# A decoder step on eight cores: one high-half buffer traded for a seventh slot for landed weight chunks

### What is the reference?

```python
def hybrid_layer(x, mem_k, mem_v, s_gla, s_hgrn, conv_buf, lb, p):
    h = rmsnorm(x, p['norm_mix_g'])
    z = h @ p['w_in']                       # q, k, v, gates of both token mixers
    ...                                      # chunked GLA and HGRN2, gated merge
    x = x + (o_mix @ p['w_out']).astype(x.dtype)
    hx = rmsnorm(x, p['norm_xattn_g'])
    mq = (hx @ p['w_mem_q']).reshape(B, L, MEM_HEADS, MEM_DH)
    ...                                      # softmax attention over 256 memory rows
    x = x + (mo @ p['w_mem_o']).astype(x.dtype)
    hf_ = rmsnorm(x, p['norm_ffn_g'])
    u = hf_ @ p['w_ffn_up']
    ...                                      # causal convolution of width 3, silu, product
    x = x + (act @ p['w_ffn_down']).astype(x.dtype)
```

### What does the change do?

The ring of raw slots gets a seventh slot, and the FFN's ring with its four extra slots an eleventh; the high-half buffers become three. The memory in use stays the same. ScalarE's copy of a split chunk now waits until the third split chunk before it is done, not the fourth. The chunk at which the longer ring begins (`start` in `slots()`) is the first FFN chunk rounded up to a multiple of the ring: 228 with six slots, 224 with seven.

```diff
-NRAW = 6
-NRAW_FFN = 10
+NRAW = 7
+NRAW_FFN = 11
 NCONST = 14
-NHIGH = 4
+NHIGH = 3
 LEAD = 3
```

### Where does the old version spend its time?

One profiled execution on the slowest core, in us unless ns is written; L12 is line 12 of the kernel. 1 busy time (PEld: TensorE's weight loads), 2 busy tenths in 40 slices (PEclk: granted clock), 3 DMA queues, 4 the chain that ended last, 5 costly groups with the idle time before them and its releaser, 6 DMA issues.

```text
span 1409.5 us, 17037 instructions; the slowest of 8 cores (1400.2 to 1409.5 us)
## 1 busy us (share of the span) xinstructions
PE 1269.4 (90%) x6894; PEld 933.5 (66%) x6894; DVE 1018.0 (72%) x1100; ACT 815.3 (58%) x866; POOL 22.7 (2%) x42
## 2 busy tenths in 40 slices
PE   4999999799999999899999999898598898987766
PEld 1566977587797979789898777575354445455332
DVE  6464685857868687786777666555589898888776
ACT  3344654555677777755544655454455656556665
POOL 0000000000000000000000000100000000000000
PEclk9998999888999999999999999988799988988999
DMA  9956666857878686967867986986999999999994
GB/s 285 333 181 222 222 219 219 289 172 259 304 250 285 238 272 229 297 227 259 277 229 262 320 300 222 303 317 220 305 352 342 340 347 333 347 324 342 343 342 181
DMA packets 57429, 391.44 MB, mean 278 GB/s; under 512 B 6988, under 2 KB 7984, under 8 KB 12608
## 3 DMA queue, kind: packets, MB, share of 16 engines
q1 hardware_dynamic: 53192, 373.90, 77.3%
q0 software_dynamic: 4160, 16.45, 3.8%
HBM read 385.46 MB, written 4.87 MB: 277 GB/s over the span
## 4 chain that ended last, share of the span: by engine, by line
PE 60%; DMA 16%; DVE 14%; ACT 6%; issue 3%; DVEq 0%; SPq 0%; ACTq 0%
DMA raw<-in_w_rest 13%; DVE wL L1427 10%; PE B L772 8%; PE B L769 8%; PE B L792 6%; PE B L793 5%; PE B L796 5%; ACT wH L1108 4%; PE B L820 3%; PE B L821 3%; PE B L830 3%; PE B L869 3%; DMA raw<-in_w_heads 2%; PE B L847 2%; PE B L907 2%
## 5 line engine op out<-in xcount | busy, mean ns | idle before, releaser
L1427 DVE TENSOR_TENSOR wL<-raw,wH 128x2048 fp32r<-128x2048 f32 (+1 forms) x336 | 758.8, 2277 | 241.6 <-ACT wH L1108 241.1
L1108 ACT ACTIVATE wH<-raw 128x2048 fp32r<-128x2048 f32 (+1 forms) x336 | 633.0, 1899 | 206.2 <-DMA raw<-in_w_rest 87.3
L769 PE MATMUL B<-wH,XA 128*84 128x512 f32 (+1 forms) x692 | 204.5, 420 | 15.4 <-ACT wH L1108 10.3
L772 PE MATMUL B<-wL,XA 128*84 128x512 f32 (+1 forms) x692 | 201.5, 416 | 15.1 <-DVE wL L1427 14.6
L772 PEld LDWEIGHTS B<-wL,XA 128*84 128x84 f32 x692 | 109.0, 162 | 85.0 <-DVE wL L1427 31.3
L769 PEld LDWEIGHTS B<-wH,XA 128*84 128x84 f32 x692 | 104.9, 161 | 70.2 <-issue 19.0
L792 PE MATMUL B<-hH,wH 128*128 128x264 f32 x384 | 100.6, 297 | 0.0
L793 PE MATMUL B<-hL,wH 128*128 128x264 f32 x384 | 98.6, 293 | 0.0
L907 PEld LDWEIGHTS B<-stack,Z 84*128 84x128 f32 x428 | 59.7, 208 | 38.1 <-ACT Z L1108 19.8
L907 PE MATMUL B<-stack,Z 84*128 84x42 f32 x428 | 59.4, 292 | 23.8 <-ACT Z L1108 14.0
L792 PEld LDWEIGHTS B<-hH,wH 128*128 128x128 f32 x384 | 75.8, 197 | 2.0 <-issue 1.4
(11 more groups left out here) (280 smaller groups left out, 1644.5 us busy)
## 6 DMA issues: line engine op xcount, KB each, us to landing
raw<-in_w_rest SPq DMA_DIRECT2D x187, 1024.0 KB, 17.3
raw<-in_w_heads SPq DMA_DIRECT2D x160, 1024.0 KB, 7.2
raw<-in_w_rest SPq DMA_DIRECT2D x8, 768.0 KB, 22.2
xa<-in_xa SPq DMA_DIRECT2D x1, 2112.0 KB, 12.0
gtok<-in_xtok POOLq DMA_DIRECT2D x1, 2048.0 KB, 15.3
s0g<-in_s_gla POOLq DMA_DIRECT2D x4, 512.0 KB, 7.7
out_gla_s<-s0g POOLq DMA_DIRECT2D x4, 512.0 KB, 4.0
mem<-in_mem POOLq DMA_DIRECT2D x4, 512.0 KB, 11.3
```

The lines of the kernel that those rows point to most:

```text
L769: pe.matmul(dst, X[:, q * QK + k, :], wh[:, k, :], start=(q == 0 and k == 0), stop=False)
L772: mm = pe.matmul(dst, X[:, q * QK + k, :], wl[:, k, :], start=False, stop=(st["last"] and k == QK - 1))
L1108: return act.activation(dst, src, ACT.Copy, scale=scale)
L1427: return dve.tensor_tensor(dst, x, y, op)
```

### What were the times without the change?

| what | before |
|---|---|
| median of 3 runs (lowest to highest) | 1423.0 us (1418.53 to 1528.81) |
| profiled execution, its own time | 1411.32 us |
| its span on the slowest core (all cores) | 1409.5 us (1400.2 to 1409.5) |
| TensorE / VectorE / ScalarE busy | 90% / 72% / 58% |
| DMA | 391.44 MB, mean 278 GB/s |
| chain that ended last | PE 60%, DMA 16%, DVE 14%, ACT 6% |
| raw chunk, issue to landing (`in_w_heads` / `in_w_rest`) | 7.2 / 17.3 us |

### What did the forecast say?

It took TensorE to set the pace up to about 1000 us and DMA to bound the FFN. The seventh slot's -9 us and the three buffers' +10 us gave a net of about 0: 1422 us, range 1400 to 1448.

### Did it help?

Slower: a run takes 2.6% more time than it did.

| | before | after |
|---|---|---|
| median of 4 runs | 1421.76 us | 1464.91 us |
| profiled execution, its own time | 1411.32 us | 1461.29 us |
| its spans by core | 1400.2 to 1409.5 us | 1436.7 to 1459.5 us |
| chain that ended last | PE 60%, DMA 16%, DVE 14%, ACT 6% | PE 58%, DVE 17%, DMA 13%, ACT 8% |

The ratio is 1.0261, with a 95% interval of 1.0202 to 1.0319. The kernel is slower, and the time lies above the range that was given. The slowest core after is core 5.

A forecast was written before the change was run, and what follows sets the result against it.

The forecast's parts named there:

- the range that was given: Whole kernel: 1400 to 1448 us, around a forecast of 1422 us.
- The size of the buffers' loss: Mixer and memory stretches: three high buffers delay splits and cost TensorE +10 us, an estimate.
- two to three exposures: Mixer and memory stretches: TensorE fully waits out a copy and a subtraction, 1.9 + 2.3 us, two to three times.
- the two chunks left ready run out: Mixer and memory stretches: delayed splits cost TensorE only if ready chunks end before a copy and subtraction, 1.9 + 2.3 us.
- The rival: ScalarE's queue: delayed splits push back copies, TensorE loses 1.9 us at 24 key tiles, 46 us; about 1460 us; chance 0.17.
- The row on such waits with four buffers: Profile before: ScalarE waited 34.2 us in 12 times for the end of a key tile; such waits become more frequent.
- The seventh slot's gain: Before the FFN: about 6 us unused DMA time recovered, 3.1 us from one more chunk in flight; -9 us at the end.
- That three buffers do in the FFN: FFN: chunks are worked off as they land, so three high buffers should do.

### Why the prediction missed

**Outcome and cause.** Giving up the fourth high buffer, one of those that take ScalarE's copy of a landed chunk, makes the loss: with that alone the kernel took 1460.63 us, ratio 1.0241, and with the whole change 1464.91 us, ratio 1.0261. The cause is what stands behind a split that waits. With three buffers and splits three chunks ahead, the split at step i can't start before TensorE is done with chunk i. In ScalarE's queue it stands ahead of small work that TensorE needs one or two chunks later; and VectorE's subtraction, which needs the split, stands ahead of such work in VectorE's queue. ScalarE's waits for TensorE ahead of a split rose from 75.2 to 298.5 us on core 3. All but about 8 us of the median core's 42 are there by the end of chunk 119, in the mixers. With some of the awaited work put ahead of the split, and still three buffers, the kernel took 1436.34 us, ratio 1.0117; with four buffers the same order gave nothing (1.0013).

The Trainium skill says in "Trainium Architecture — The Big Picture" (Inside one NeuronCore) that each engine has its own instruction stream and that engines synchronize only through semaphores. The trace agrees: ScalarE's copies of mixed tokens waited for no engine at chunk 60, and yet started 2.1 us after TensorE had turned to the next chunk instead of 0.2, because the split ahead of them in their own stream had waited.

**The size of the buffers' loss: the failed step.** The prediction counted two to three exposures of a copy and a subtraction (4.2 us), 10 us in all, and charged them only where "the two chunks left ready run out". That was the wrong wait. On core 3 the high half of a mixer chunk was ready 7.1 us (median) before TensorE's first matmul on it after the change, 9.5 us before it, and never less than 0.9 us. For low halves TensorE waited 3.8 us in two waits, 2.8 us before (core 3, 60 to 600 us). What came late was the other work behind the split: in the same stretch the waits for mixed tokens (`AX`) rose from 5.2 to 12.1 us and those for decay sums (`cum`) from 5.7 to 12.5. The stretch from chunk 7 to 119 grew by 32.2 us (517.6 to 549.8, medians), with three buffers alone by 27.4. Half of that is idle time of TensorE: 32.2 us for 16.2, with three buffers alone 31.1.

**The other half was not in the sum at all: the clock.** TensorE's busy time in that stretch grew from 501.6 to 518.5 us for the same matmuls, with three buffers alone to 514.1. By the trace's clock records the array ran at half speed, 1.2 of 2.4 GHz, for 54.6 us of that stretch before, for 88.8 after, and for 81.9 with three buffers alone (medians). One case: behind a wait of 2.70 us where there had been one of 0.83, the granted clock of the next 12 us was 0.65 instead of 0.79. With some of the awaited work put ahead of the split the time at half speed is 61.4 us, idle time 22.6 and busy time 505.0 us. The Trainium skill, "TensorE: Matmul & The Clock Gate" (Part 1), says that the gate goes by how busy TensorE has been of late; by that, idle time is paid for a second time. The traces agree: three buffers alone added 14.9 us of idle time and 12.5 us of busy time. The whole change's 16.0 and 16.9 us are not a clean case, as two of its cores also had more than 110 us at 0.81 of full speed there.

**The rival.** The prediction's own rival had the mechanism, delayed splits that push back what stands behind them, and named a time of about 1460 us. That the time is so near is luck, as its place and its price were wrong: it charged 1.9 us at each of 24 key tiles, and on core 3 the run of key tiles and values from chunk 75 to 87 lost nothing. The large steps lie where a group of heads hands over, with results that TensorE needs at once, and the clock is in it nowhere. It deserved to be the main case. The row on such waits with four buffers, 12 for key tiles with 34.2 us in all, was read as a count of waits, and what stands behind each wait in the queue was not looked at.

**The seventh slot's gain: a head start as predicted, nothing at the end.** The prediction gave the seventh slot 9 us: the FFN's extra slots fill about five chunks earlier, and what that puts ahead reaches the end. They did fill earlier: the first needs chunk 216 done and not 221, which on core 3 was at 1008 us, and from 1010 us on the DMA share is 0.99. At the end of chunk 223, 131.7 MB were left to move where 133.4 were before (133.2 with three buffers alone), 1.7 MB or, at 337 GB/s, 5 us ahead rather than 9 (medians). But 350 us later 15.1 MB were left with the change, 15.4 before and 14.9 with three buffers alone. The mean rate in between was (131.7 - 15.1) / 350 = 333 GB/s, against 337 before and 338 with three buffers alone. So the head start was given back through a lower rate, and the step that failed here is that it reaches the end. Why the rate was lower, at a share of DMA of 1.00 in both, isn't settled.

**That three buffers do in the FFN** was right: from the end of chunk 223 to the last, the cores took 401 us before, 401 us with the change and 400 us with three buffers alone (medians).

**What stays open.** With some of the awaited work ahead of the split the loss was only about halved (ratio 1.012 to 1.013, from 1.024 to 1.026). That the rest is of the same kind is argued from the trace and was not tried: at chunk 60 TensorE still waited 3.23 us for VectorE's part of the mixed tokens, which stood behind a subtraction and the next group's decays, although ScalarE's copies were through in time. Some 5 us arise between the memory keys and the end of the attention, and were not looked into. The slowest core after, core 5, had a lower clock still in the mixers (0.77 in 400 to 500 us, against 0.98 before). Part of that is the 122 us at 0.81 of full speed that it and, with 112 us, core 4 had there; why those two cores were hit isn't known.

### What carries over to other kernels?

A buffer count also sets which event an in-order engine blocks on. Before one is given up, write down for each queue what stands behind the instruction that waits for the buffer, and who needs it how soon; a wait that costs its own engine nothing can stop another one. Follow it through the next engine too: a late split made VectorE's subtraction late, and with it what stood behind that. Then part of the cost can be avoided: put the short, awaited work ahead of the long split, on every engine that has it. Here that gave back about half of a loss of 2.4%. Letting the wait refer to an older chunk, with splits two chunks ahead instead of three, is the other way, but it had its own price: 23 us in the FFN, with three buffers as with four, and in the mixers 9 us more idle time with four buffers.

When TensorE sets the pace, each us of new idle time should be counted at one and a half to two times if the clock falls behind such waits. In the mixers three buffers alone added 14.9 us of idle and 12.5 of busy time, and with the awaited work ahead of the split 6.4 and 3.4.

### What did the runs show of the hardware?

More waits of a few us came with a lower clock: with three buffers alone, 15 us more idle time in the mixers came with 27 us more at half speed (81.9 for 54.6) and 12.5 us more busy time for the same matmuls. Behind one wait of 2.70 us the granted clock of the next 12 us was 0.65, and behind one of 0.83 us at the same place 0.79.

Beside full and half speed the clock records have a level of 0.81. In the profile after it stands on cores 4 and 5 alone, with 112 and 122 us in the mixers, and not on cores 6 and 7 of the same die.

A busy share hid all this: in the mixers' window 500 to 600 us TensorE was 94.2% busy before and 96.7% after, but finished 24 chunks before and 22 after (core 3), on a kernel that was 28 us behind by then.
